# Turning tiles by DMA transposes from SyncE instead of on TensorE, in a four-layer encoder on eight cores

### What does this kernel compute?

```python
for i in range(4):
    h = rms_norm(x, norm_mix_g[i])                 # over 1024 features
    o, k, v = diff_attn(h) if i % 2 == 0 else window_attn(h)
    x = x + o
    x = x + square(relu(rms_norm(x, norm_mlp_g[i]) @ w_up)) @ w_down
y = rms_norm(x, final_norm_g)

def diff_out(o, subln_g, w_o, lam_init):           # o: heads x 128
    return (rms_norm(o, subln_g) * (1.0 - lam_init)).reshape(B, S, 1024) @ w_o
```

### Which lines change?

All transposes leave TensorE. SyncE issues DMA transposes from SBUF to SBUF instead; users wait on the DMA's semaphore, and there is no PSUM bank and no copy out of it. The norm weights are multiplied in by VectorE ahead of the turn, from a copy broadcast over partitions (`gain`, reloaded for each norm); the weights of the group norm are multiplied in by GpSimd in a second pass. There are three buffers for norm tiles instead of two, and squares are written into them rather than into a scratch of their own. Most of the first loads of X go from SyncE's to GpSimd's queue, the times in `Order` are new, and the scratch for descriptors is set to 8192 bytes.

```diff
-        for ns, kind, cost in ((0, "SQ", 0), (1900, "HN", 0), (4300, "NT", 8 * mm_ns(128))):
-            self.later(at + ns - self.clk, (kind, ("N", 0), t), cost)
+        ns = self.slot_free(at - self.clk)
+        self.later(ns, ("SQ", ("N", 0), t))
+        self.later(ns + 1900, ("HN", ("N", 0), t))
+        self.later(ns + 3300, ("NT", ("N", 0), t))
...
-CHAIN = (("F2", 1400), ("F4", 5200), ("F5", 6400), ("T", 11800))
+CHAIN = (("F2", 1400), ("F4", 5200), ("F5", 6400), ("T", 9500))
...
         # TensorE, norm tile
-                for c in range(8 if t < 16 else 4):
-                    m = pe.transpose(pbf[:, c * 128:c * 128 + 128], hn_ap(ph, HN_SLOT[(ph, t)], t)[:, c * 128:(c + 1) * 128], ident[:, :])
...
         # VectorE, norm tile
-                dve.tensor_scalar(hn_ap(ph, HN_SLOT[(ph, t)], t), x_of(t), stats[:, 2 * NT + t:2 * NT + t + 1], None, ALU.mult).then_inc(
-                    v_hn.sem, v_hn.up((ph, t)))
-                    m = dve.tensor_tensor(HT[:, :, t * 128:t * 128 + 128], pbf.rearrange("p (c w) -> p c w", c=8),
-                                          gT[:, norm_gain(ph), :].unsqueeze(2).to_broadcast([128, 8, 128]), ALU.mult)
+                    m = dve.scalar_tensor_tensor(hn_ap(ph, slot, t), x_of(t), stats[:, 2 * NT + t:2 * NT + t + 1], gain[:, :], ALU.mult, ALU.mult)
...
         # GpSimd, F5
-                pool.tensor_tensor(otok_all(r, R, G), oab_s(r, 0, R, G, 0, 128), fc(r, R, G, 7).unsqueeze(2).to_broadcast([R, G, 128]),
+                pool.tensor_tensor(o0, o0, fc(r, R, G, 7).unsqueeze(2).to_broadcast([R, G, 128]), ALU.mult).then_inc(
+                    p_fin.sem, p_fin.up((li, "n", f)))
+                pool.wait_ge(p_fin.sem, p_fin[(li, "n", f)])
+                pool.tensor_tensor(otok_all(r, R, G), o0, gsub[0:R, li // 2, :].unsqueeze(1).to_broadcast([R, G, 128]),
                                    ALU.mult).then_inc(p_tok.sem, p_tok.up((li, f)))
...
         # SyncE
+            if kind == "NT":
+                sp.wait_ge(v_hn.sem, v_hn[(ph, t)])
+                    sp.dma_start_transpose(out=HT[:, :, t * 128:t * 128 + 128], in_=hn_ap(ph, slot, t)).then_inc(
+                        d_nt[slot].sem, d_nt[slot].up((ph, t), 16))
...
+            elif kind in ("KT", "KC"):
+                if kind == "KC":
+                    sp.dma_start_transpose(out=KT_ap(h % 2, 0, 128, NTOK + i * 512, NTOK + i * 512 + 512).rearrange("p (t r) -> p t r", t=4),
+                                           in_=bf(A_CK + i * 1024, 512)).then_inc(d_kc[i].sem, d_kc[i].up((li, h), 16))
+                else:
+                    sp.wait_ge(p_cast.sem, p_cast[(li, "K", h, i)])
+                    sp.dma_start_transpose(out=KT_ap(h % 2, 0, 128, i * 256, i * 256 + n2 * R).rearrange("p (t r) -> p t r", t=n2),
+                                           in_=ktok_ap(k % 3, R, n2 * 128)).then_inc(d_kt[k % 3].sem, d_kt[k % 3].up((li, h, i), 16))
+            elif kind == "T":
+                sp.wait_ge(p_tok.sem, p_tok[(li, f)])
+                sp.dma_start_transpose(out=OT_ap(h % 3, q[0][0], q[0][0] + G * R).rearrange("p (t r) -> p t r", t=G),
+                                       in_=otok_flat(f % 3, R, G)).then_inc(d_ot[f % 3].sem, d_ot[f % 3].up((li, f), 16))
```

More of the change, by code:

```diff
@@ L24 @@
 NRING = 6
+NHN = 3
+DMA_SCRATCH = 8192
 LN_SHIFT = 20
@@ L129, in __init__ @@
         self.out, self.done, self.clk, self.due = [], set(), 0.0, []
-        self.hold, self.rest = [], None
+        self.hold, self.rest, self.turned = [], None, []
     def put(self, item, ns=0.0):
@@ L228, in __init__ @@
         self.order, self.li = order, li
-        self.big, self.small, self.sums, self.chain = deque(), [], deque(), []
+        self.big, self.small, self.sums, self.chain = deque(), deque(), deque(), []
+        self.turns = deque()
         self.at, self.ready, self.fin, self.sum_credit = {}, {}, 0, 0.0
@@ L263, in sort_head @@
             item, ns = self.big.popleft()
-            at = self.at.get(("KV", self.li) + item[2:4] + (1,), self.order.clk - 1000) + 2000 if item[0] == "KT" else 0
-            self.small.append((at, item, ns))
+            if item[0] == "Q":
+                self.small.append((item, ns))
+            else:
+                at = self.at.get(("KV", self.li) + item[2:4] + (1,), self.order.clk - 1000) + 1800 if item[0] == "KT" else 0
+                self.turns.append((at, item))
     def give(self):
@@ L279, in until @@
             self.sort_head()
-            if any(x[1] == item for x in self.small):
+            if any(x[1] == item for x in self.turns):
                 while item not in self.order.done:
-                    _, it, ns = self.small.pop(0)
-                    self.put_big(it, ns)
+                    self.put_big(self.turns.popleft()[1], 0)
+            elif any(x[0] == item or item[0] == "Q" and x[0][1:4] == item[1:4] for x in self.small):
+                while item not in self.order.done:
+                    self.put_big(*self.small.popleft())
             else:
@@ L303, in open_sum, with links @@
         return self.sums and self.ready.get((2 * self.sums[0][2] + 1, GRP_OF[self.sums[0][3]]), 1e18) <= self.order.clk
-    def links(self, transposes=False):
+    def links(self):
         order = self.order
[L307 to L326, removed]
+        while self.turns and self.turns[0][0] <= order.clk:
+            self.put_big(self.turns.popleft()[1], 0)
+        while self.chain and self.chain[0][0] <= order.clk:
+            item = self.chain.pop(0)[1]
+            if item[0] == "T":
+                if item[3] >= 3:
+                    for t in GA[item[4]]["tiles"]:
+                        self.sums_until(("O", self.li, (item[3] - 3) // 2, t, 1))
+                self.ready[item[3:5]] = order.clk + 3200
+            order.put(item)
     def slot(self):
-        if self.links(True):
-            return True
+        self.links()
         self.sort_head()
[L332 to L337, removed]
+        if self.small:
+            self.put_big(*self.small.popleft())
+        elif self.sum_credit >= 1 and self.open_sum():
             self.sum_credit -= 1
             self.sum_half()
-            return True
-        return False
     def finished(self, h, gi):
@@ L347, in finished @@
             self.links()
[L348 to L351, removed]
         order.put(("F1", li, fin, h, gi))
         for kind, ns in CHAIN:
-            self.chain.append((order.clk + ns, (kind, li, fin, h, gi), len(GA[gi]["q"]) * mm_ns(128) if kind == "T" else 0))
+            self.chain.append((order.clk + ns, (kind, li, fin, h, gi)))
         self.chain.sort(key=lambda x: x[0])
@@ L596, in build_order @@
     order = Order()
-    for i in range(8):
+    for i in range(6):
+        order.put(("EF", i))
+    order.clk = 13000.0
+    for i, t in enumerate(list(range(9)) + [16] + list(range(9, 16))):
+        order.landed(t, (13000, 19000, 21000, 23000)[i] if i < 4 else 25000 + 2500 * (i - 4))
+    order.need(("NT", ("N", 0), 0))
+    for i in (6, 7):
         order.put(("EF", i))
@@ L611, in build_order, with gain_of, with_gains @@
     stage_end(order)
-    return order.out
+    return with_gains(order.out)
+def gain_of(ph):
+    return {"N": 2 * ph[1], "M": 2 * ph[1] + 1}[ph[0]] if ph[0] != "F" else 8
+def with_gains(items):
+    final_turn = {gain_of(it[1]): i for i, it in enumerate(items) if it[0] == "NT"}
+    at = {i: g + 1 for g, i in final_turn.items()}
+    out = []
+    for i, it in enumerate(items):
+        out.append(it)
+        if i in at:
+            out.append(("GL", at[i]))
+    return out
 def weight_of(it):
@@ L961, in _build @@
     d_tab = signal("d_tab")
-    d_idf = signal("d_idf")
-    d_g = signal("d_g")
+    d_sub = signal("d_sub")
+    d_gain = signal("d_gain")
+    d_nt = [signal(f"d_nt{i}") for i in range(NHN)]
     d_x = [signal(f"d_x{t}") for t in range(NT)]
@@ L968, in _build @@
     d_ck = signal("d_ck")
+    d_kt = [signal(f"d_kt{i}") for i in range(3)]
+    d_kc = [signal(f"d_kc{i}") for i in range(2)]
+    d_ot = [signal(f"d_ot{i}") for i in range(3)]
+    d_bkt = [signal(f"d_bkt{i}") for i in range(2)]
+    d_bkc = signal("d_bkc")
     d_cv = [signal(f"d_cv{i}") for i in range(2)]
@@ L993, in _build @@
             KV_KEY[(it[1], k)] = it[2:4]
[L995 to L999, removed]
+    FIN_OF = {(it[1],) + it[3:5]: it[2] for it in ORDER if it[0] == "F1"}
+    assert all(f % 3 == FIN_OF[(li, h + 1, gi)] % 3 for (li, h, gi), f in FIN_OF.items() if h < 7)
     def use_done(w):
@@ L1035, in wait_norm @@
         def wait_norm(keys):
-            pe.wait_ge(v_norm.sem, latest_norm(keys))
+            for i in range(NHN):
+                own = [d_nt[i][key] for key in keys if HN_SLOT[key] == i]
+                if own:
+                    pe.wait_ge(d_nt[i].sem, max(own))
         def attention_tile(it):
@@ L1050, in attention_tile @@
                 for sub in subs:
[L1051 to L1054, removed]
```

(54 more changed lines are left out.)

347 lines of the change are left out of this document (132 added, 215 removed).

### What does the profiler show before the change?

How to read it: one execution, slowest core, us unless ns; L and a number is a source line. 1 busy time by engine, 2 the same in 40 slices (tenths; PEclk the granted TensorE clock), 3 DMA queues, 4 the chain that set the end, 5 groups by cost and what they waited for, 6 DMA issues and landing times.

```text
span 3591.7 us, 77735 instructions; the slowest of 8 cores (3585.0 to 3591.7 us)
## 1 busy us (share of the span) xinstructions
PE 3365.6 (94%) x25980; PEld 1851.8 (52%) x25980; DVE 1929.8 (54%) x3824; ACT 1468.0 (41%) x2787; POOL 787.7 (22%) x1392
## 2 busy tenths in 40 slices
PE   6999997999998989999989999989999988899999
PEld 4666664444444544444457666544444454444444
DVE  5456667545436664454454666664453466633444
ACT  4566656213124762131246666652222256412222
POOL 2545443101010001010135544420101010001110
PEclk8999999999999999999999999999999999999999
DMA  6524231445463215463653333304635432256563
GB/s 145 82 54 67 49 58 23 65 59 84 58 88 43 33 13 81 61 89 53 87 74 62 62 55 58 59 14 64 87 55 85 57 45 32 33 77 89 102 92 86
DMA packets 355307, 231.88 MB, mean 65 GB/s; under 512 B 95178, under 2 KB 313268, under 8 KB 354932
## 3 DMA queue, kind: packets, MB, share of 16 engines
q0 software_dynamic: 275648, 173.24, 36.8%
q1 hardware_dynamic: 79284, 53.68, 4.8%
HBM read 356.43 MB, written 43.78 MB: 111 GB/s over the span
## 4 chain that ended last, share of the span: by engine, by line
PE 81%; issue 7%; DVE 6%; ACT 4%; POOL 1%; DVEq 0%; ACTq 0%; DMA 0%; POOLq 0%; SPq 0%
PE ps L1342 25%; PE ps L1309 25%; PE ps L1088 6%; PE ps L1133 6%; PE ps L1058 4%; PE ps L1292 3%; PE ps L1105 3%; PE ps L1177 2%; PE ps L1272 2%; PE ps L1357 2%; DVE X L1515 1%; DVE ARENA L1539 1%; DVE HT L1546 1%; PE ps L1223 1%; ACT ARENA L1447 1%
## 5 line engine op out<-in xcount | busy, mean ns | idle before, releaser
L1309 PE MATMUL ps<-HT,RING 128*128 128x512 bf16 (+1 forms) x5120 | 925.0, 342 | 0.0
L1342 PE MATMUL ps<-RING,ARENA 128*128 128x512 bf16 x4096 | 894.9, 379 | 0.0
L1515 DVE TENSOR_TENSOR X<-ps,X 128x512 f32<-128x512 f32 x832 | 569.2, 690 | 583.7 <-PE ps L1342 459.6
L1504 ACT ACTIVATE ARENA<-ps 128x512 f32<-128x512 f32 (+1 forms) x640 | 322.0, 524 | 1289.2 <-PE ps L1309 1279.1
L1309 PEld LDWEIGHTS ps<-HT,RING 128*128 128x128 bf16 x5120 | 430.5, 98 | 483.0 <-issue 5.1
L1773 DVE TENSOR_TENSOR ARENA<-ARENA 128x512 bf16<-128x512 f32 (+1 forms) x640 | 372.8, 599 | 537.7 <-ACT ARENA L1504 537.7
L1342 PEld LDWEIGHTS ps<-RING,ARENA 128*128 128x128 bf16 x4096 | 398.0, 98 | 470.9 <-issue 0.5
L1447 ACT ACTIVATE ARENA<-ps 128x1024 bf16<-128x1024 f32 (+2 forms) x608 | 554.8, 962 | 178.7 <-PE ps L1058 174.1
L1793 POOL DMA_DIRECT2D RING<-mlp_w_up x128 | 112.9, 884 | 1354.5 <-PE ps L1342 399.4
L1088 PE MATMUL ps<-ARENA 128*128 128x129 bf16 x4640 | 336.2, 222 | 19.2 <-ACT ARENA L1456 8.7
L1088 PEld LDWEIGHTS ps<-ARENA 128*128 128x128 bf16 x4640 | 288.0, 99 | 72.6 <-issue 38.5
(11 more groups left out here) (119 smaller groups left out, 2996.5 us busy)
## 6 DMA issues: line engine op xcount, KB each, us to landing
RING<-mlp_w_up POOLq DMA_DIRECT2D x128, 512.0 KB, 8.5
RING<-mlp_w_down POOLq DMA_DIRECT2D x128, 512.0 KB, 14.3
a_k_prompt<-ARENA SPq DMA_DIRECT2D x128, 128.0 KB, 1.9
a_v_prompt<-ARENA SPq DMA_DIRECT2D x128, 128.0 KB, 2.0
RING<-a_w_qkv POOLq DMA_DIRECT2D x48, 256.0 KB, 6.2
RING<-b_w_qkv POOLq DMA_DIRECT2D x18, 512.0 KB, 6.2
X<-x_prompt SPq DMA_DIRECT2D x16, 512.0 KB, 9.7
y_prompt<-ARENA SPq DMA_DIRECT2D x16, 512.0 KB, 2.6
```

The lines of the kernel that those rows point to most:

```text
L1309: m = pe.matmul(PS[bank][:, 0:m1 - m0], ring_w(w, 256)[:, c, (fcc % 2) * 128:(fcc % 2) * 128 + 128], hT_ap(c, m0, m1), start=(c == 0), sto ...
L1342: m = pe.matmul(PS[bank][0:R, :], AT_ap(fcc, lc, lc + R), ring_o(w, fcc % 2, dh), start=(fcc == 0), stop=(fcc == 7))
L1504: act.activation(out=rel_ap(relus % 3, m1 - m0), in_=PS[BANK[it]][:, 0:m1 - m0], func=AF.Relu).then_inc(a_relu.sem, a_relu.up(it[1:]))
L1515: return dve.tensor_tensor(X[0:R, t, dh * 512:dh * 512 + 512], PS[bank][0:R, :], X[0:R, t, dh * 512:dh * 512 + 512], ALU.add)
```

### How fast was the old version?

| | before |
|---|---|
| median of three runs | 3593.89 us |
| span of the profiled execution | 3591.7 us (cores 3585.0 to 3591.7) |
| profiled execution's own time | not listed apart; the three runs took 3591.97, 3593.89 and 3700.13 us |
| mean granted TensorE clock of that core | 0.992 |
| TensorE busy / VectorE / ScalarE / GpSimd | 94% / 54% / 41% / 22% |
| DMA moved, mean | 231.88 MB, 65 GB/s |
| packets | 355307, of these under 2 KB 313268 |

### Did it help?

Change in run time: +1.7%.

The changed kernel takes 1.0168 times the time of the kernel before (95% interval 1.0146 to 1.0190): some 3654 us (3658.27 and 3648.93) where the kernel before takes 3594. The forecast was 3400 us.

A forecast was written before the change was run, and what follows sets the result against it. TensorE was taken to set the end, with 81% of the chain of waits and busy 94% of the span. 3594 - 173 - 50 + 30 = 3401 us; likeliest 3400, range 3310 to 3560.

The forecast's parts named there:

- transposes off TensorE: On TensorE: turns of norm tiles 84.5, finished groups 39.2, keys 38.9 and cached keys 10.5 us leave, together 173 us.
- half of the idle time ahead of them: TensorE idles 99 us just ahead of its turns; only half, 50 us, counted as gained, since operands are needed later.
- turns that aren't hidden: At the start and where a stage begins on fresh norm tiles, DMA turns delay the kernel: 30 us charged.
- Most turns are issued long before their use, so most of this is hidden: On the DMA: most of some 670 us of norm-tile turning, spread over the span, was expected to cost nothing.
- its busy share, 42%: Across the span the DMA is 42% busy; some 670 us of DMA time for 136 norm tiles comes beside that.
- The clock: On TensorE: taken to be at the full clock nearly throughout, with no term for a change.
- The start: First 60 us, DMA share already 0.97: turns not hidden, charged within 30 us shared with stages beginning on fresh norm tiles.
- 77 ns for a packet: DMA cost from the weight queue; with 1,024 packets a norm tile, 4.9 us a tile, some 670 us for 136.
- A norm at 1246 ns: On VectorE: multiplying norm weights in makes a norm like the final norm's 1246 ns; the 1218 ns PSUM copy goes.
- GpSimd's second pass: On GpSimd: one more pass per finished group, with GpSimd not the limit; no time charged.
- The rival: Stage-end bursts: tiles taking 10 us make weights and tiles 20 us late at some 16 bursts; about 3700 us; slower by over 2%: 0.14.

### Why was the prediction wrong?

It said 3400 us, 5% faster; measured were some 3654 us, 1.7% slower. Its sum was 3594 - 173 (transposes off TensorE) - 50 (half of the idle time ahead of them) + 30 (turns that aren't hidden). In the profiles TensorE's busy time fell by 85 us instead of 173, and its idle time rose by 150 us where the other two terms made it fall by 20.

- **The main cause.** Turning mixer A's keys, cached keys and finished groups through the DMA cost about 72 us: with these alone back on TensorE, in mixer A's old order, and all else as changed, the kernel took 3582 us, 11 less than before the change. These turns stand in short loops: three buffers for groups, one for cached keys, and a GpSimd that works in order. ScalarE waited 124.5 us for groups' turns to land, GpSimd 117.0 for cached keys', and TensorE stood still behind them, 73.9 us at the copy out of its accumulators alone.
- **The step that failed** is "Most turns are issued long before their use, so most of this is hidden", with 30 us charged for what isn't. It holds for norm tiles ahead of MLP and mixer B. It is wrong for mixer A and for the start. Start and mixer A lost 146 us, although TensorE had fewer matmuls there. The prediction priced the DMA by its busy share, 42%, where the latency at the moment of use counted: a group's turn lands in 2.3 us at the median but in up to 9.6, a cached-key turn in 8.1. The late ones had loads beside them: 30 of the 32 turns of cached keys met loads that GpSimd had issued, mostly the next head's weights, and took 4.7 to 14.1 us; the two that met none took 2.4.
- **One wait in order did most of it.** With the load of the next cached keys a quarter of a head later, and every turn still on the DMA, GpSimd's wait fell from 117.0 to 5.2 us and the kernel took 3615 us, though these turns still landed in 7.7 us at the median; with the cached keys alone turned by TensorE it took 3604. So some 40 of the 72 us hang on GpSimd's wait for that turn, and some 50 on the turns of the cached keys in all; the intervals of the two kernels overlap, so their difference may be noise.
- **The clock**, of which the prediction only said that it is full, took a share. The mean granted clock fell from 0.992 to 0.959: TensorE was at half clock for 305 us of its span instead of 59. This followed idle stretches: once, after 6 us almost without a matmul, it was granted 0.50 for the next 7 us. The same matmuls got longer; these are mixer A's five largest groups before the change and after it:

```profile
L1088 PE MATMUL ps<-ARENA 128*128 128x129 bf16 x4640 | 336.2, 222 | 19.2 <-ACT ARENA L1456 8.7 <-DVE ARENA L1630 8.4 <-issue 1.1
L1133 PE MATMUL ps<-RING,HT 128*128 128x256 bf16 (+1 forms) x2176 | 273.7, 275 | 4.8 <-DVE X L1515 2.8 <-DVE HT L1546 1.2 <-DVE ARENA L1690 0.6
L1058 PE MATMUL ps<-ARENA 64*128 64x256 bf16 (+2 forms) x2592 | 197.4, 260 | 22.7 <-ACT ARENA L1447 12.2 <-DVE ARENA L1681 6.4 <-DVE ARENA L1657 1.6
L1177 PE MATMUL ps<-RING,ARENA 128*128 128x512 bf16 x512 | 151.4, 382 | 17.7 <-DVE X L1515 8.6 <-DVE ARENA L1690 5.5 <-DVE HT L1546 1.2
L1105 PE MATMUL ps<-HT,RING 128*128 128x512 bf16 (+1 forms) x640 | 141.1, 350 | 6.6 <-DVE HT L1546 4.4 <-DVE ARENA L1681 0.8 <-DVE ARENA L1676 0.6
```

```profile
L1106 PE MATMUL ps<-ARENA 128*128 128x129 bf16 x4640 | 344.9, 226 | 85.0 <-ACT ARENA L1414 73.9 <-DVE ARENA L1579 10.0 <-POOL ARENA L1774 0.9
L1140 PE MATMUL ps<-RING,HT 128*128 128x256 bf16 (+1 forms) x2176 | 290.9, 285 | 5.8 <-DVE ARENA L1620 4.1 <-DVE ARENA L1606 0.9 <-DVE X L1473 0.4
L1076 PE MATMUL ps<-ARENA 64*128 64x256 bf16 (+2 forms) x2592 | 207.3, 266 | 91.5 <-DMA ARENA<-ARENA 59.0 <-ACT ARENA L1405 24.5 <-issue 3.1
L1162 PE MATMUL ps<-RING,ARENA 128*128 128x512 bf16 x512 | 159.3, 399 | 29.5 <-DVE X L1473 28.2 <-issue 0.2
L1123 PE MATMUL ps<-HT,RING 128*128 128x512 bf16 (+1 forms) x640 | 149.1, 369 | 74.9 <-DMA HT<-ARENA 74.8
```

  They are 52 us longer in sum. That is a part of why only 85 us left TensorE's busy time. Added up group by group, the transposes were 180 us (the forecast left out mixer B's 7) and all other matmuls grew by 47, so 134 us are gone from the sum of the groups. Busy time counts once what several groups cover together, and it fell by less. With mixer A's turns back on TensorE the clock was 0.978 in the mean, 161 us at half clock.
- **The start** was charged as a part of the 30 us and lost 60, together with head 0 of the first mixer A. Of these, 24 come back when the first stage's 17 norm tiles are turned by TensorE (second head at 185.5 us instead of 210.0), 21 when mixer A's keys, cached keys and groups are (188.6), and 10 when the loads of X are held back (199.7). These three weren't run together, so whether they add up is open, and each is read from one execution. The first four turns took 19.1 us to land at the median, beside the loads of weights and X; with the loads of X held back they landed by 35.7 us instead of 59.5. The loads of the first 60 us:

```profile
X<-x_prompt POOLq DMA_DIRECT2D x12, 512.0 KB, 50.2
...
RING<-a_w_qkv POOLq DMA_DIRECT2D x6, 256.0 KB, 33.9
...
HT<-ARENA SPq DMA_TRANSPOSE x4, 19.1
```

- **The gain was real where turns had slack.** MLP and mixer B got 81 us shorter: TensorE was busy 54 us less there and stood still 27 us less. Some three quarters of the norm tiles' transposes stood in these stretches, about 63 of 84.5 us. Mixer B still waits 37.2 us for turned keys.
- **The DMA's own time was overrated.** 77 ns for a packet was taken from the weight queue. SyncE's queue has 243,212 packets more and 15.6% instead of 4.8% of 16 engines: (0.156 x 3657 - 0.048 x 3592) x 16 us / 243,212 = 26 ns a packet, a third. So a packet was three times as cheap as forecast and the kernel still slower. The Trainium skill, Advanced Engine Details and Errata, X-Bar Transpose (TRN2), has transposing DMAs as fast as plain ones. In the trace after the change this holds for a packet and not for a byte: on SyncE's queue the turns' packets of 256 bytes took 26 ns in the mean, and the plain ones of 512 bytes 28. No run here loads the DMA with turns alone, so their full rate isn't shown; it wasn't what decided.
- **VectorE and GpSimd.** A norm at 1246 ns was forecast and 1284 measured. GpSimd's second pass was called harmless. Without it the kernel with the later load took 3602 instead of 3615 us, with intervals that overlap, so it cost perhaps 12 us and may have cost less.
- **The rival** had the turns collide with the weights, in the bursts at a stage's end, with 3700 us. It asked what happens if a norm tile takes 10 us instead of 5. The collision is real: the 42 turns of norm tiles that met loads took 12.1 us at the median. But it didn't cost what the rival said, for the MLP stages with those bursts became faster; it cost time in mixer A and at the start. That the measured time lies nearer to 3700 than to 3400 us is in this respect luck. The Trainium skill, DMA: Bandwidth & Descriptors, Issuing engines are not separate DMA queues, says that DMAs of all issuing engines end on the same 16 engines and interleave. The trace agrees: cached-key turns from SyncE beside weight loads from GpSimd land in 8.1 us at the median, and in 2.4 at best.

What stays open: whether the new order of mixer A's items has a part in the 72 us, since it went back together with the turns. And with the cached keys alone on TensorE, heads 1 to 7 of the second mixer A take 480.1 us, no less than before the change (477.8), though TensorE has lost the turns of keys and groups there. ScalarE's 91.9 us of waiting for group turns is the likely reason; a fourth group buffer, or groups' turns alone on TensorE, wasn't tried.

### What carries over to other kernels?

Moving work off the engine that sets the end pays only where its replacement's latency, at its worst and beside the transfers of that moment, fits into the slack of the loop that it stands in: so count buffers and in-order engines on that loop, stage by stage, before subtracting busy time. Here norm tiles had such slack ahead of MLP and mixer B, and the groups and cached keys of attention had not. A wait placed early in the order of an engine that also does urgent work is worth moving first: a quarter of a head gave back 40 us.

### What did the runs show of the hardware?

A stretch of 6 us almost without matmuls cost twice: once itself, and again because the granted clock was 0.50 (1.2 GHz) for the next 7 us; in the first mixer A this came about once a head, at half clock for 3 to 10 us each. A transposing DMA of 128 x 256 elements or less landed in 2.3 us at the median and 4.5 at most when no load of GpSimd was under way, and the same instruction in 5.2 at the median and up to 9.6 when one was. All 504 transposing DMAs of SyncE landed in the order of their issue. Turning is cheap for the DMA engines themselves, 26 ns for a packet of 256 bytes on SyncE's queue; a plain packet of 512 bytes there took 28.
